# Attention summed by parts, in pairs of query tiles, and eight squares before the last expert block

## The chip, the cores and the metric

One core of a Trainium2 chip runs the whole program. The time is the device time of one execution in microseconds. Engines are named as the profile names them: PE is TensorE (PEld its weight loads), DVE VectorE, ACT ScalarE, POOL GpSimd, SP SyncE, which issues most DMAs.

## What is computed

One layer of a decoder trunk over 2048 tokens of width 1024: a token mixing (gated chunks and attention), a cross-attention to a memory, a mixture of experts and a last norm. The change touches the attention of the mixing and the last norm.

```python
def stick_breaking_attention(q, k, v):
    ...
        z = jnp.einsum('bhqd,bhkd->bhqk', qi, kh).astype(jnp.float32) * scale
        strict = key_pos[None, :] < q_pos[:, None]
        log_1mb = jnp.where(strict, jax.nn.log_sigmoid(-z), 0.0)
        after = lax.cumsum(log_1mb, axis=3, reverse=True) - log_1mb
        a = jnp.where(strict, jnp.exp(jax.nn.log_sigmoid(z) + after), 0.0)
        return jnp.einsum('bhqk,bhkd->bhqd', a.astype(vh.dtype), vh)
...
        x = x + hierarchical_moe(h, w_group[l], b_group[l], w_router[l], b_router[l], w1[l], w3[l], w2[l])
    return rmsnorm(x, norm_final)
```

Every query t breaks a stick backwards over the keys before it. With left(s) the product of sigmoid(-z) over the keys from s up to t, a weight is a(s) = left(s+1) - left(s), and the output is the sum of a(s) v(s).

## The kernel before

The program is a row of stages; `attend_stick` (from line 634) is the attention. It has four pairs of heads, 16 query tiles of 128 and four chunks of 512 keys. A *unit* is one tile's scores against one chunk for one head (`side`) of a pair; a tile's first chunk, the one with its own diagonal, makes its *head* units, which have 128, 256, 384 or 512 keys, and the chunks below have 512. There are 320 units, 80 a pair of heads, ordered by pair, tile, chunk downwards, side. Two units of both sides make a *step*.

Each engine runs its own list, and semaphores join them. In one step TensorE computes the scores into `z_ps` (four PSUM banks, lines 738 to 755), then the transposes of the step before the last (`turn_pair`, line 757, into the one buffer `t_ps`), then the product of values and weights of the step before that (`gather_values`, line 768, into `o_ps`). The transposes wait for `wait_copies(pe, n - 2)`, that is until ScalarE has copied the transposes before them out of `t_ps`. ScalarE turns scores into sigmoids in place (line 799), copies transposes to `weight_t` (line 807) and finished tiles out of `o_ps` (line 813). VectorE scans a unit's sigmoids from `z_ps` into a row `left` (line 838); scores wait for scans, since these free the banks. GpSimd subtracts neighbours of `left` to make the weights (line 704), which TensorE transposes. SyncE loads q, k and v per pair (lines 707 to 734): chunk 0 of k and v has two buffers, the others one, which are loaded again as their last readers finish.

At the program's end `run_experts` (from line 2200) works through blocks of tokens. `Finish` (from line 2093) then normalizes 16 tiles of 128 rows in groups of four: `square` on ScalarE, `mean` on VectorE, `root` (a power) on GpSimd, `scale` on VectorE, `store` on SyncE; the rows of the last two blocks are fetched, added and put out apart. ScalarE takes four squares before it scales the last block's output (`square_first`, line 2411).

Of the kernel before, what the change touches and what calls it, by code (L numbers as in the profile page):

```python
# [15 lines left out]
P = 128  # L16
BANK = 512
# [568 lines left out]
class StickLoads:  # L586
# [15 lines left out]
    def other_chunks(self, s):  # L602
        self.k_other = s.sbuf("k_other", [P, self.chunks - 1, 2, BANK], F32R)
        self.v_other = s.sbuf("v_other", [P, self.chunks - 1, self.per, 2 * self.head_dim])

# [3 lines left out]
    def values(self, pair, c):  # L609
        return self.v_other[:, c - 1] if c else self.v_first[:, pair % 2]  # L610

# [22 lines left out]
def attend_stick(nc, within, qt, kt, v, loads, out_loads, ident, rows_of, above, yb_t):  # L634
# [19 lines left out]
    SLOTS, W_SLOTS, T_SLOTS, LEFTS = 4, 8, 6, 4  # L654
    HALF = P // 2
    halves = [slice(0, HALF), slice(HALF, P)]
    T_AT, AV_AT, OUT_AT = 4, 6, 7

    with ExitStack() as stack:
# [3 lines left out]
        any_row = s.sbuf("any_row", [P, BANK])  # L663
        left = s.sbuf("left", [P, LEFTS, tokens + 1])
        weight = s.sbuf("weight", [P, W_SLOTS, BANK])
# [5 lines left out]
        left_set = s.sem("left_set")  # L671
        z_done, leave_done, scanned, weight_done = (s.sem(n) for n in ("z_done", "leave_done", "scanned", "weight_done"))
# [5 lines left out]
        def past(n):  # L678
            return n // 2 + 1

# [8 lines left out]
        with nc.Block() as block:  # L689
            @block.gpsimd  # L690
            def _(pool):
                nc.gpsimd.memset(left[:, :, P::P], 1.0).then_inc(left_set, 1)
                nc.gpsimd.memset(any_row[:], 1.0).then_inc(left_set, 1)
                pool.wait_ge(left_set, 2)
                for n, (pair, i, c, side, keys, head_of_tile, _) in enumerate(units):
                    if pair and i < LEFTS // 2 and head_of_tile and side == 0:
                        pool.wait_ge(weight_done, n)
                        nc.gpsimd.memset(left[:, 2 * i:2 * i + 2, (i + 1) * P::P], 1.0).then_inc(left_set, 1)
                        pool.wait_ge(left_set, 2 + (pair - 1) * (LEFTS // 2) + i + 1)
                    pool.wait_ge(scanned, n + 1)  # L700
                    if n >= W_SLOTS:
                        pool.wait_ge(t_done, (n - W_SLOTS) // 2 + 1)
                    row = left[:, (2 * i + side) % LEFTS]
                    nc.gpsimd.tensor_tensor(weight[:, n % W_SLOTS, 0:keys], row[:, c * BANK + 1:c * BANK + keys + 1],  # L704
                                            row[:, c * BANK:c * BANK + keys], ALU.subtract).then_inc(weight_done, 1)

            @block.sync
            def _(sp):
                for c in range(1, chunks):
                    loads.load_k(sp, kt, 0, c)  # L710
                    loads.load_q(sp, qt, 0, c)
                    loads.load_v(sp, v, 0, c)
                for pair in range(pairs - 1):
                    if pair:
                        sp.wait_ge(av_done, past(pair * per_pair - 1))
# [7 lines left out]
                    loads.load_v(sp, v, pair + 1, 0)  # L723
                    for g in range(chunks - 1):
# [7 lines left out]
                    for c in range(chunks - 1, 0, -1):  # L732
                        sp.wait_ge(av_done, past(last_of[(pair, tiles - 1, c)]))
                        loads.load_v(sp, v, pair + 1, c)

            @block.tensor
            def _(pe):
                def scores(n):
# [4 lines left out]
                    wait_past(pe, scanned, n + 2 - SLOTS)  # L743
# [13 lines left out]
                def turn_pair(n):  # L757
# [3 lines left out]
                    for unit in (n, n + 1):  # L761
                        pe.wait_ge(weight_done, unit + 1)
# [1850 lines left out]
```

## Time and profile before

| | us |
|---|---|
| three runs | 2547.68, 2548.67, 2550.94 |
| median | 2548.67 |
| the profiled execution | 2550.09 |
| its span in the trace | 2548.2 |

The span leaves out 1.9 us around the traced instructions. The mean granted clock of TensorE is 0.982 of 2.4 GHz. Times in the rows count from the span's start; a row of a timeline merges neighbouring instructions of one line (x is their number) and may be followed by the idle time of its engine before it and what ended that. A product of fp32 operands stands as two matmul records.

### The profile page before, as it was taken

How to read it: one execution, taken by the hardware profiler on the slowest of the kernel's cores; microseconds unless marked ns; L12 is line 12 of the kernel's file. 1: busy time of each engine (PE TensorE's matmuls, PEld its weight loads, DVE VectorE, ACT ScalarE, POOL GpSimd, SP SyncE). 2: the span in 40 equal slices, each digit the busy share in tenths (PEclk: the TensorE clock that was granted, in tenths of full speed). 3: DMA queues.
4: the chain of work that ended last, by engine and by line, in shares of the span. 5: the costliest groups of instructions: out<-in, count | busy, mean ns of one | idle time of the engine just before them, and what ended most of it. 6: DMA issues, size and time to landing. Idle time of an engine off the chain costs nothing. (4 is left out here: it accounts for less than half of the span.)

```text
span 2548.2 us, 46051 instructions
## 1 busy us (share of the span) xinstructions
PE 2436.3 (96%) x15690; PEld 2024.1 (79%) x15691; DVE 1435.3 (56%) x1843; ACT 1186.4 (47%) x2115; POOL 548.8 (22%) x654
## 2 busy tenths in 40 slices
PE   9999999999999999999999999799999999999992
PEld 7888888777777788887888888688877888888882
DVE  5221344598898844444343434758988655565654
ACT  5221211387887611233232321447877645465643
POOL 1000011377777400000000000012222211112112
PEclk9999999999999999999999999899999999999996
DMA  7443322304210143423232322549999765586758
GB/s 264 149 149 117 107 87 112 100 31 175 76 36 23 50 158 104 190 63 98 92 116 91 106 84 91 193 150 386 388 380 364 259 229 204 192 289 202 282 176 307
DMA packets 146480, 424.76 MB, mean 167 GB/s; under 512 B 22602, under 2 KB 31306, under 8 KB 145328
## 3 DMA queue, kind: packets, MB, share of 16 engines
q1 hardware_dynamic: 131952, 387.93, 41.3%
q0 software_dynamic: 14400, 35.05, 5.7%
q8 instruction: 89, 1.46, 0.2%
q14 instruction: 39, 0.32, 0.0%
HBM read 339.65 MB, written 100.66 MB: 173 GB/s over the span
## 5 line engine op out<-in xcount | busy, mean ns | idle before, releaser
L1899 DVE TENSOR_TENSOR moe_w_lo<-moe_w_lo_raw,moe_w_hi (+1 forms) x256 | 298.5, 1221 | 61.1 <-ACT moe_w_hi L1895 55.4
L704 POOL TENSOR_TENSOR stick_weight<-stick_left 128x512 f32<-128x512 f32 (+3 forms) x320 | 288.5, 911 | 87.1 <-DVE stick_left L838 71.3
L1895 ACT CAST moe_w_hi<-moe_w_lo_raw (+1 forms) x256 | 255.3, 1052 | 51.5 <-DMA moe_w_lo_raw<-in_w 26.1
L838 DVE TENSOR_TENSOR_SCAN stick_left<-stick_z_ps,stick_left,stick_any_row 128x512 f32<-128x512 f32 x192 | 236.1, 1270 | 28.4 <-ACT stick_z_ps L799 26.7
L799 ACT ACTIVATE stick_z_ps<-stick_z_ps 128x512 f32<-128x512 f32 (+3 forms) x320 | 168.2, 536 | 62.5 <-PE stick_z_ps L747 45.9
L77 PE MATMUL exp_g_ps<-moe_w_hi,exp_x_hi 128*128 x376 | 151.7, 404 | 11.1 <-DVE exp_x_lo L2429 11.1
L807 ACT COPY stick_weight_t<-stick_t_ps 128x512 f32<-128x512 f32 (+3 forms) x320 | 152.0, 531 | 12.9 <-PE stick_t_ps L765 11.8
L77 PE MATMUL proj_z_ps<-proj_w_hi,proj_h_hi 128*128 128x512 f32 x384 | 151.8, 395 | 2.5 <-DVE proj_h_lo L411 2.5
L2453 DVE TENSOR_TENSOR moe_w_lo<-moe_w_lo_raw,moe_w_hi 128x1024 f32 (+1 forms) x128 | 148.2, 1221 | 8.8 <-ACT moe_w_hi L2409 8.8
L77 PE MATMUL exp_y_ps<-moe_w_hi,exp_h_hi 128*128 128x512 f32 x376 | 150.4, 400 | 2.3 <-DVE exp_h_lo L2449 2.3
L79 PE MATMUL proj_z_ps<-proj_w_hi,proj_h_lo 128*128 128x512 f32 x384 | 150.1, 391 | 0.0
L78 PE MATMUL proj_z_ps<-proj_w_lo,proj_h_hi 128*128 128x512 f32 x384 | 150.0, 391 | 0.0
L79 PE MATMUL exp_g_ps<-moe_w_hi,exp_x_lo 128*128 x376 | 147.5, 392 | 0.0
L78 PE MATMUL exp_g_ps<-moe_w_lo,exp_x_hi 128*128 x376 | 147.1, 391 | 0.0
L79 PE MATMUL exp_y_ps<-moe_w_hi,exp_h_lo 128*128 128x512 f32 x376 | 147.0, 391 | 0.0
L78 PE MATMUL exp_y_ps<-moe_w_lo,exp_h_hi 128*128 x376 | 146.7, 390 | 0.0
L79 PE MATMUL exp_u_ps<-moe_w_hi,exp_x_lo 128*128 x376 | 146.6, 390 | 0.0
L77 PE MATMUL exp_u_ps<-moe_w_hi,exp_x_hi 128*128 x376 | 146.3, 389 | 0.0
L78 PE MATMUL exp_u_ps<-moe_w_lo,exp_x_hi 128*128 x376 | 146.3, 389 | 0.0
L2409 ACT CAST moe_w_hi<-moe_w_lo_raw 128x1024 fp32r (+1 forms) x128 | 127.0, 1066 | 3.9 <-DMA moe_w_lo_raw<-in_w 3.9
L2375 ACT CAST exp_x_hi<-exp_x_ps 128x512 fp32r<-128x512 f32 x96 | 51.5, 588 | 152.3 <-PE exp_x_ps L2485 152.3
L2400 ACT ACTIVATE exp_y<-exp_y_ps,all_slot_gates 128x512 f32<-128x512 f32 x94 | 59.6, 687 | 128.6 <-PE exp_y_ps L79 122.9
(318 smaller groups left out, 5646.8 us busy)
## 6 DMA issues: line engine op xcount, KB each, us to landing
moe_w_lo_raw<-in_w SPq DMA_DIRECT2D x384, 512.0 KB, 12.9
proj_w_lo_raw<-in_w_in SPq DMA_DIRECT2D x40, 256.0 KB, 6.3
proj_xs<-in_x SPq DMA_DIRECT2D x16, 512.0 KB, 4.5
qt_scratch<-proj_qk_out SPq DMA_DIRECT2D x16, 512.0 KB, 2.9
kt_scratch<-proj_qk_out SPq DMA_DIRECT2D x16, 512.0 KB, 2.8
mix_q<-qt_scratch SPq DMA_DIRECT2D x16, 512.0 KB, 5.5
mix_out_xs<-in_x SPq DMA_DIRECT2D x16, 512.0 KB, 4.4
x_scratch<-mix_out_xs SPq DMA_DIRECT2D x16, 512.0 KB, 3.0
```

The lines of the kernel that those rows point to most:

```text
L77: pe.matmul(out, left_hi, right_hi, start=first, stop=False)
L78: pe.matmul(out, left_hi, right_lo, start=False, stop=False)
L79: return pe.matmul(out, left_lo, right_hi, start=False, stop=last)
L704: nc.gpsimd.tensor_tensor(weight[:, n % W_SLOTS, 0:keys], row[:, c * BANK + 1:c * BANK + keys + 1], row[:, c * BANK:c * BANK + keys], ALU. ...
L799: nc.scalar.activation(z, z, ACT.Sigmoid, scale=-1.0).then_inc(leave_done, 1)
L807: last = nc.scalar.copy(kept(n, half, blocks), turned(half, blocks))
L838: nc.vector.tensor_tensor_scan(row[:, c * BANK:c * BANK + keys][:, ::-1], back, any_row[:, 0:keys], start, ALU.mult, ALU.bypass).then_inc( ...
L1895: nc.scalar.copy(self.w13_hi[:, self.w13_at(e, i)], self.w13_raw[:, self.w13_at(e, i)]).then_inc(self.w13_cut, 1)
L1899: ops.tensor_tensor(self.w13_lo[:, self.w13_at(e, i)], self.w13_raw[:, self.w13_at(e, i)], as_f32(self.w13_hi[:, self.w13_at(e, i)]), ALU. ...
L2400: last = nc.scalar.activation(y_sb[:, part * BANK:(part + 1) * BANK], y_ps[:, part * BANK:(part + 1) * BANK], ACT.Copy, scale=slot_gates[: ...
L2409: nc.scalar.copy(w2_hi[:, i], w2_raw[:, w2_at(e, i)]).then_inc(w2_cut, 1)
L2453: nc.vector.tensor_tensor(w2_lo[:, w2_at(e, i)], w2_raw[:, w2_at(e, i)], as_f32(w2_hi[:, i]), ALU.subtract).then_inc(w2_ready, 1)
```

## The change

The sum of a(s) v(s) is summed by parts: it becomes minus the sum of left(s) (v(s) - v(s-1)) and an edge term. So GpSimd's subtraction per unit goes, TensorE transposes `left` itself, and instead the values are replaced by their differences, once per pair of heads and chunk: SyncE loads the values a second time, shifted by one row (`load_above`, into `v_above`, one buffer for chunk 0 and one for all others), and GpSimd cuts (`cut_values`): a masked copy of the values to `edges` and two subtractions. Units are ordered by pairs of tiles, so that the units of four (two tiles, two sides) share a chunk and its values; `gather_values` does these four at once, with 256 moving columns, every second step. For a head group one more block is multiplied with the edges, against a row of ones for the first tile (`fill_ones`). Sigmoids go to a buffer of three slots in SBUF, `kept_share`, from which the scan reads; scores now wait for sigmoids, sigmoids for scans.

At the end ScalarE squares eight tiles instead of four before the last output, VectorE scales the first group before the second group's mean, and GpSimd takes the second root ahead of fetching the late rows.

```diff
     for pair in range(pairs):
-        for i in range(tiles):
-            for c in range(i // per, -1, -1):
-                keys = (i % per + 1) * P if c == i // per else BANK
-                for side in range(2):
-                    units.append((pair, i, c, side, keys, c == i // per, c == 0))
+        for first in range(0, tiles, 2):
+            for c in range(first // per, -1, -1):
+                for i in (first, first + 1):
+                    keys = (i % per + 1) * P if c == i // per else BANK
+                    for side in range(2):
+                        units.append((pair, i, c, side, keys, c == i // per, c == 0))
...
-    SLOTS, W_SLOTS, T_SLOTS, LEFTS = 4, 8, 6, 4
+    SLOTS, K_SLOTS, T_SLOTS, LEFTS = 4, 3, 8, 4
...
-    T_AT, AV_AT, OUT_AT = 4, 6, 7
+    T_AT, AV_AT, OUT_AT = 4, 8, 9
...
+                def cut_values(at):
+                    pair, c = turns[at]
+                    pool.wait_ge(loads.v_loaded[c], 16 * (pair + 1))
+                    nc.gpsimd.affine_select(out=loads.edges(pair, c), in_=loads.values(pair, c), compare_op=ALU.not_equal, fill=0.0,
+                                            base=1 - P, pattern=[[0, per], [0, 2 * head_dim]], channel_multiplier=1).then_inc(edge_set, 1)
+                    pool.wait_ge(edge_set, at + 1)
+                    pool.wait_ge(loads.above_loaded[1 if c else 0], loads.above_count(pairs, pair, c))
+                    nc.gpsimd.tensor_tensor(loads.edges(pair, c), loads.edges(pair, c), loads.above(c), ALU.subtract).then_inc(edge_cut, 1)
+                    nc.gpsimd.tensor_tensor(loads.values(pair, c), loads.values(pair, c), loads.above(c), ALU.subtract).then_inc(v_cut, 1)
...
+                for at in range(chunks):
+                    cut_values(at)
+                for pair in range(pairs):
+                    for n in range(pair * per_pair, (pair + 1) * per_pair, 4):
+                        if units[n][5]:
+                            fill_ones(n)
+                        if pair < pairs - 1 and n == pair * per_pair + per_pair // 2 // 4 * 4:
+                            cut_values(turns.index((pair + 1, 0)))
+                    if pair < pairs - 1:
+                        for c in range(chunks - 1, 0, -1):
+                            cut_values(turns.index((pair + 1, c)))
...
-                    wait_past(pe, scanned, n + 2 - SLOTS)
+                    wait_past(pe, leave_done, n + 2 - SLOTS)
...
-                            last = nc.tensor.matmul(o_ps[cut, i % 2, 0:P], loads.values(pair, c)[:, b, cut], weight_t[:, (n + side) % T_SLOTS, b],
-                                                    start=head_of_tile and b == 0, stop=end_of_tile and b == blocks - 1)
+                            of = (n + side) % T_SLOTS
+                            last = nc.tensor.matmul(o_ps[cut, at, 0:2 * P], loads.values(pair, c)[:, b, cut],
+                                                    weight_t[:, of:of + 3:2, b].rearrange("p i a q -> p i (a q)"),
+                                                    start=head_of_tile and b == 0, stop=end_of_tile and not head_of_tile and b == blocks - 1)
+                    if head_of_tile:
+                        pe.wait_ge(ones_set, (pair * tiles + i) // 2 + 1)
...
-                    if n >= AV_AT:
+                    if n >= AV_AT and n % 4 == 0:
                         gather_values(n - AV_AT)
...
-                    nc.scalar.activation(z, z, ACT.Sigmoid, scale=-1.0).then_inc(leave_done, 1)
+                    wait_past(act, scanned, n + 1 - K_SLOTS)
+                    nc.scalar.activation(kept_share[:, n % K_SLOTS, 0:keys], z, ACT.Sigmoid, scale=-1.0).then_inc(leave_done, 1)
...
-                for g in range(1, len(finish.groups())):
+                finish.root(nc, pool, half, 1)
+                finish.fetch(nc, 2, finish.late, 1)
+                for g in range(2, len(finish.groups())):
...
-                    for n in range(4):
+                    for n in range(2 * finish.GROUP):
...
-                for g in range(1, groups):
+                finish.scale(nc, dve, 0)
+                finish.mean(nc, dve, 1)
+                for g in range(2, groups):
```

GpSimd at the start of the attention, before: it fills two constants and goes on to the weights, unit by unit.

```order
L692 MEMSET stick_left 128x4x16
L693 MEMSET stick_any_row 128x512
L704 TENSOR_TENSOR stick_weight<-stick_left 128x128 [waits stick_scanned,stick_left_set]
L704 TENSOR_TENSOR stick_weight<-stick_left 128x128 [waits stick_scanned]
L704 TENSOR_TENSOR stick_weight<-stick_left 128x256 [waits stick_scanned] x2
```

And in the changed kernel, from the second of the four chunks on (`stick_v_above` holds the shifted values, `stick_weight_t` receives the ones):

```order
L738 AFFINE_SELECT stick_e_other<-stick_v_other 128x512 [waits mix_v_loaded1]
L742 TENSOR_TENSOR stick_e_other<-stick_e_other,stick_v_above 128x512 [waits stick_above_loaded1,stick_edge_set]
L743 TENSOR_TENSOR stick_v_other<-stick_v_other,stick_v_above 128x512
L738 AFFINE_SELECT stick_e_other<-stick_v_other 128x512 [waits mix_v_loaded2]
L742 TENSOR_TENSOR stick_e_other<-stick_e_other,stick_v_above 128x512 [waits stick_above_loaded1,stick_edge_set]
L743 TENSOR_TENSOR stick_v_other<-stick_v_other,stick_v_above 128x512
L738 AFFINE_SELECT stick_e_other<-stick_v_other 128x512 [waits mix_v_loaded3]
L742 TENSOR_TENSOR stick_e_other<-stick_e_other,stick_v_above 128x512 [waits stick_above_loaded1,stick_edge_set]
L743 TENSOR_TENSOR stick_v_other<-stick_v_other,stick_v_above 128x512
L749 MEMSET stick_weight_t 128x2x128 x2
```

The ones for the first tiles stand behind the cuts of all four chunks; later those of a pair's first tile stand, in the same way, behind the cuts of its chunks 3, 2 and 1.

SyncE before, from the last of the nine loads at the stage's start to the end of the first pair of heads:

```order
L621 DMA stick_v_other<-v_scratch 128x4x128
L616 DMA mix_k_first<-kt_scratch 128x2x512 [waits mix_v_loaded0,mix_k_loaded0]
L621 DMA mix_v_first<-v_scratch 128x4x128
L625 DMA mix_q<-qt_scratch 128x2x512 [waits stick_z_done] x3
L616 DMA stick_k_other<-kt_scratch 128x2x512 [waits stick_z_done] x3
L625 DMA mix_q<-qt_scratch 128x2x512 [waits stick_z_done]
L621 DMA stick_v_other<-v_scratch 128x4x128 [waits stick_av_done] x3
```

SyncE in the changed kernel, from the same load on:

```order
L648 DMA stick_v_other<-v_scratch 128x4x128
L632 DMA stick_v_above<-v_scratch 128x4x128
L632 DMA stick_v_above<-v_scratch 128x4x128 [waits stick_v_cut,stick_edge_cut] x2
L643 DMA mix_k_first<-kt_scratch 128x2x512 [waits mix_v_loaded0,mix_k_loaded0]
L648 DMA mix_v_first<-v_scratch 128x4x128
L635 DMA stick_v_above<-v_scratch 127x128 [waits stick_v_cut,stick_edge_cut]
L636 DMA stick_v_above<-v_scratch 128x3x128
L652 DMA mix_q<-qt_scratch 128x2x512 [waits stick_z_done] x3
L643 DMA stick_k_other<-kt_scratch 128x2x512 [waits stick_z_done] x3
L652 DMA mix_q<-qt_scratch 128x2x512 [waits stick_z_done]
L648 DMA stick_v_other<-v_scratch 128x4x128 [waits stick_av_done]
L632 DMA stick_v_above<-v_scratch 128x4x128 [waits stick_v_cut,stick_edge_cut]
```

Each shifted load but the first waits for the cut before it, and at a pair's end the values of chunks 3, 2 and 1 alternate with shifted loads that wait in the same way.

TensorE among full units, before (one step; `stick_t_ps` are transposes, `stick_o_ps` is the gather, `stick_z_ps` the scores):

```order
L765 MATMUL stick_t_ps<-all_ident,stick_weight 128x64 [waits stick_weight_done,stick_copied]
L765 MATMUL stick_t_ps<-all_ident,stick_weight 128x64 x7
L765 MATMUL stick_t_ps<-all_ident,stick_weight 128x64 [waits stick_weight_done]
L765 MATMUL stick_t_ps<-all_ident,stick_weight 128x64 x7
L779 MATMUL stick_o_ps<-stick_weight_t,stick_v_other 64x128 [waits stick_copied]
L779 MATMUL stick_o_ps<-stick_weight_t,stick_v_other 64x128 x7
L747 MATMUL stick_z_ps<-stick_k_other,mix_q 128x512 [waits stick_scanned]
L747 MATMUL stick_z_ps<-stick_k_other,mix_q 128x512 x5
```

The same place in the changed kernel, two steps:

```order
L828 MATMUL stick_t_ps<-all_ident,stick_left 128x64 [waits stick_scanned,stick_copied]
L828 MATMUL stick_t_ps<-all_ident,stick_left 128x64 x7
L828 MATMUL stick_t_ps<-all_ident,stick_left 128x64 [waits stick_scanned]
L828 MATMUL stick_t_ps<-all_ident,stick_left 128x64 x7
L808 MATMUL stick_z_ps<-mix_k_first,mix_q 128x512 [waits stick_leave_done]
L808 MATMUL stick_z_ps<-mix_k_first,mix_q 128x512 x5
L828 MATMUL stick_t_ps<-all_ident,stick_left 128x64 [waits stick_scanned,stick_copied]
L828 MATMUL stick_t_ps<-all_ident,stick_left 128x64 x7
L828 MATMUL stick_t_ps<-all_ident,stick_left 128x64 [waits stick_scanned]
L828 MATMUL stick_t_ps<-all_ident,stick_left 128x64 x7
L844 MATMUL stick_o_ps<-stick_weight_t,stick_v_other 64x256 [waits stick_copied]
L844 MATMUL stick_o_ps<-stick_weight_t,stick_v_other 64x256 x7
```

Between two sets of transposes there now stands either scores alone or a gather of four units and scores; each set still waits for the copies of the one before.

## Rows read from the trace of the kernel before

**Rows 1.** Windows: stretch, length, busy us (instructions) per engine, clock, DMA share, GB/s

```profile
484.00:864.50 380.50, 364.25 (x5568) 290.73 (x5568) 331.32 (x320) 303.88 (x705) 290.04 (x328) 0.99 0.22 72
```

**Rows 2.** Timeline of TensorE among full units: start, length, what, count

```profile
666.13 0.96 PE L747 MATMUL stick_z_ps<-stick_k_other,mix_q 64*128 64x512 f32 x6
666.93 0.66 PE L765 MATMUL stick_t_ps<-all_ident,stick_weight 64*128 64x64 f32 x16
667.52 1.09 PE L779 MATMUL stick_o_ps<-stick_weight_t,mix_v_first 128*64 128x128 f32 x16
668.54 0.97 PE L747 MATMUL stick_z_ps<-mix_k_first,mix_q 64*128 64x512 f32 x6
```

**Rows 3.** Groups of VectorE, shapes kept apart: count, busy us, mean ns, idle before

```profile
L838 DVE TENSOR_TENSOR_SCAN stick_left<-stick_z_ps,stick_left,stick_any_row 128x512 f32<-128x512 f32 x192 | 236.1, 1270 | 28.4 <-ACT stick_z_ps L799 26.7
```

**Rows 4.** Waits in the attention stage: us in total, times, longest

```profile
PEld stick_z_ps L747 <- DVE stick_left L838: 28.9, 79, 1.2
...
PE stick_z_ps L747 <- DVE stick_left L838: 11.9, 28, 1.0
```

**Rows 5.** Timeline of SyncE: the last q load of two pairs

```profile
669.54 0.36 SPq L625 DMA_DIRECT2D mix_q<-qt_scratch  x1
...
763.16 0.36 SPq L625 DMA_DIRECT2D mix_q<-qt_scratch  x1
```

**Rows 6.** Timeline of SyncE at the stage's start: the last of nine loads

```profile
490.23 0.67 SPq L621 DMA_DIRECT2D stick_v_other<-v_scratch  x1
```

**Rows 7.** Landing of v loads: issued 484 to 496, 582, 671 to 676

```profile
DMA to landing us min/median/max: 7.0/8.8/10.0
...
DMA to landing us min/median/max: 2.7/2.7/2.7
...
DMA to landing us min/median/max: 2.8/4.0/4.0
```

**Rows 8.** Groups of GpSimd, shapes kept apart

```profile
L704 POOL TENSOR_TENSOR stick_weight<-stick_left 128x512 f32<-128x512 f32 x224 | 232.8, 1039 | 78.3 <-DVE stick_left L838 63.8
...
L704 POOL TENSOR_TENSOR stick_weight<-stick_left 128x128 f32<-128x128 f32 x32 | 12.1, 397 | 2.2 <-DVE stick_left L838 2.0
```

**Rows 9.** Timeline of TensorE at the stage's start

```profile
484.17 0.55 PE L747 MATMUL stick_z_ps<-mix_k_first,mix_q 64*128 64x128 f32 x6 [1.71 <-PEq L191]
...
492.84 1.12 PE L779 MATMUL stick_o_ps<-stick_weight_t,mix_v_first 128*64 128x128 f32 x8
```

**Rows 10.** Windows at the stage's start

```profile
494.00:496.00 2.00, 2.00 (x20) 1.60 (x22) 0.42 (x1) 0.57 (x2) 0.70 (x2) 0.50 1.08 368
```

**Rows 11.** Timeline of TensorE: fp32 products of 256 columns, cross-attention

```profile
1113.86 3.40 PE L1680 MATMUL cross_z_ps<-kv_key_t,cross_wq_t 128*128 128x256 f32 x15
```

**Rows 12.** Timeline of TensorE and ScalarE: a set of transposes and its copies

```profile
701.69 0.75 PE L765 MATMUL stick_t_ps<-all_ident,stick_weight 64*128 64x64 f32 x16
...
702.48 1.07 ACT L807 COPY stick_weight_t<-stick_t_ps 128x512 f32<-128x512 f32 x2
```

**Rows 13.** Timeline of GpSimd at the end

```profile
2501.69 1.05 POOL L2168 TENSOR_TENSOR all_end_stat<-all_end_stat,all_half 128x4 f32<-128x4 f32 x1 [3.49 <-DVE all_end_stat L2162]
...
2512.95 2.02 POOL L2168 TENSOR_TENSOR all_end_stat<-all_end_stat,all_half 128x4 f32<-128x4 f32 x1 [4.57 <-DVE all_end_stat L2162]
```

**Rows 14.** End: timelines of VectorE and ScalarE; squares and landing of eight tiles

```profile
2512.77 4.87 DVE L2173 SCALAR_TENSOR_TENSOR all_end_hi<-all_end_hi,all_end_stat,all_end_gains 128x1024 f32<-128x1024 f32 x4
...
2506.63 1.27 ACT L2400 ACTIVATE exp_y<-exp_y_ps,all_slot_gates 128x512 f32<-128x512 f32 x2 [5.72 <-POOLq L2349]
...
L2154 ACT ACTIVATE all_end_junk<-all_end_hi x8: 1055/1056/1077, 2496.0 to 2511.5; 128x1024 bf16<-128x1024 f32 x8
L2154 ACT ACTIVATION_READ_ACCUMULATOR all_end_junk<-all_end_hi x8: 186/187/210, 2497.0 to 2512.5; 128x1 f32 x8
...
DMA to landing us min/median/max: 3.3/7.9/16.3
```

**Rows 15.** Windows at the end

```profile
2518.00:2522.00 4.00, 0.00 (x0) 0.00 (x0) 4.00 (x4) 3.73 (x7) 1.88 (x1) 0.50 1.02 410
```

More of the change, by code:

```diff
@@ L610, in values, with edges, above, turns @@
         return self.v_other[:, c - 1] if c else self.v_first[:, pair % 2]
+    def edges(self, pair, c):
+        return self.e_other[:, c - 1] if c else self.e_first[:, pair % 2]
+    def above(self, c):
+        return self.v_above[:, 1 if c else 0]
+    def turns(self, pairs):
+        return [(0, c) for c in range(self.chunks)] + [(pair, c) for pair in range(1, pairs) for c in [0, *range(self.chunks - 1, 0, -1)]]
+    def above_count(self, pairs, pair, c):
+        at = self.turns(pairs).index((pair, c))
+        return 32 * (pair + 1) if c == 0 else 16 * sum(of > 0 for _, of in self.turns(pairs)[:at + 1])
+    def load_above(self, sp, v, pair, c):
+        d, cut = self.head_dim, slice(2 * pair * self.head_dim, 2 * (pair + 1) * self.head_dim)
+        if c:
+            sp.dma_start(self.above(c), v[c * BANK - 1:(c + 1) * BANK - 1, cut].rearrange("(n p) d -> p n d", p=P)
+                         ).then_inc(self.above_loaded[1], 16)
+        else:
+            sp.dma_start(self.above(c)[1:P, 0], v[0:P - 1, cut]).then_inc(self.above_loaded[0], 16)
+            sp.dma_start(self.above(c)[:, 1:self.per], v[P - 1:BANK - 1, cut].rearrange("(n p) d -> p n d", p=P)
+                         ).then_inc(self.above_loaded[0], 16)
     def rows(self, side):
@@ L691, in _ @@
             def _(pool):
[L692 to L705, printed above, removed]
+                nc.gpsimd.memset(loads.above(0)[0:1, 0], 0.0).then_inc(row_set, 1)
@@ L712, in _ @@
                     loads.load_v(sp, v, 0, c)
+                for c in range(1, chunks):
+                    load_above(sp, 0, c)
                 for pair in range(pairs - 1):
                     if pair:
-                        sp.wait_ge(av_done, past(pair * per_pair - 1))
+                        sp.wait_ge(av_done, gathered(pair * per_pair - 1))
                     if pair == 1:
@@ L732, in _ @@
                     for c in range(chunks - 1, 0, -1):
-                        sp.wait_ge(av_done, past(last_of[(pair, tiles - 1, c)]))
+                        sp.wait_ge(av_done, gathered(last_of[(pair, tiles - 1, c)]))
                         loads.load_v(sp, v, pair + 1, c)
+                        load_above(sp, pair + 1, c)
             @block.tensor
@@ L761, in turn_pair @@
                     for unit in (n, n + 1):
-                        pe.wait_ge(weight_done, unit + 1)
-                        for b in range(units[n][4] // P):
+                        pe.wait_ge(scanned, unit + 1)
+                        _, i, c, side, keys, _, _ = units[unit]
+                        for b in range(keys // P):
+                            at = c * BANK + b * P
                             for half, cut in enumerate(halves):
-                                last = nc.tensor.transpose(t_ps[:, half, unit % 2, b], weight[cut, unit % W_SLOTS, b * P:(b + 1) * P], ident[cut, cut])
+                                last = nc.tensor.transpose(t_ps[:, half, unit % 2, b], left[cut, (2 * i + side) % LEFTS, at:at + P], ident[cut, cut])
                     last.then_inc(t_done, 1)
@@ L820, in _ @@
                     w = n - OUT_AT
-                    if w >= 0 and w % 2 == 1 and units[w][6]:
+                    if w >= 0 and w % 4 == 0 and units[w][6]:
                         put_out(w)
```

62 lines of the change are left out of this document (45 added, 17 removed).

## The prediction

> **What bounds the kernel now.** First the stretches: the change rewrites the attention stage, 484.0 to 864.5 us. There TensorE is busy for 364 of 380.5 us, VectorE 331, ScalarE 304, GpSimd 290 [rows 1]. Four engines in step: shares don't say which ends last, so I read TensorE's timeline where only full units run. Two units (one step) are scores 0.80 us, transposes 0.59, gather 1.02, and the next scores begin at once: 2.41 us [rows 2]. Two scans of 1.27 us that overlap a little fit beside that [rows 3]. So TensorE bounds the full steps. GpSimd's subtractions, nearly all of its 290 us [rows 1], set nothing there; what TensorE waits for elsewhere is a score bank that a scan still holds, 28.9 + 11.9 us in the stage [rows 4]. One pair of heads takes 763.16 - 669.54 = 93.62 us, between the q loads that its last scores release [rows 5]: 24 full steps make 57.8, so the 16 steps at the heads of tiles take 35.8.
>
> **The start: a wait that wasn't there.** GpSimd must cut the values of all four chunks before it writes its first row of ones, and TensorE's first gather waits for that row. The cuts wait for shifted values that all come through one buffer. Chunk 1's are issued behind nine loads, and the last of these is issued at 490.23 and takes 10.0 us [rows 6, 7]: landed 500.2. The nine, six of 512 KB and three of 256, land within 16.2 us of the stage's start, 1.08 per 256 KB; chunk 0's shifted values now go ahead of them and chunk 1's behind, so 500.2 + 2.2 = 502.4. Then twice: two subtractions (1.04 us each, as this shape takes in the old subtraction [rows 8]), 0.1 us for SyncE, and a quiet load of 2.7 us [rows 7]. So 502.4 + 2.1 = 504.5; + 2.8 + 2.1 = 509.4; + 2.8 + 2.1 = 514.3; + 0.4 for the row of ones (a subtraction of a quarter of the shape's columns takes 0.40 [rows 8]) = 514.7. TensorE stands there from about 493: in the trace the gather at this place begins at 492.84 and takes 1.1 us [rows 9], so the next scores start at 493.9. After the edge product these start at about 515.5 instead: **+21.6 us**. The z banks, freed earlier, hide none of it, since TensorE takes its instructions in order. Ends: +17 (loads as short as they get) and +24.
>
> **The boundaries of the pairs.** The same chain stands there thrice: the ones for a new pair's first tile come, on GpSimd, after the cuts of chunks 3, 2 and 1, whose loads SyncE issues behind the last q load. From the last scores of a pair: q and v issued, v of chunk 3 landed after 4.7 us (0.7 to issue, 4.0 to land where three follow one another [rows 7]); a masked copy, priced as a subtraction of its shape, and two subtractions, 3.1 with what lies between: 7.9; the next shifted load, 2.8, and its subtractions: 12.8; once more: 17.7; ones: 18.0. TensorE, from the same scores, has 1.7 us left of its cycle, 5.0 for the last full group, 4.3 for the small head group behind it (cycles as below) and 1.0 to the edge product: 12.0. It stands 6.0 us each time (4 to 8): **+18**.
>
> **Clock.** In the trace TensorE idles for 1.71 us before this stage [rows 9], and behind that the granted clock is 0.50, that is 1.2 instead of 2.4 GHz, still at 494 to 496 [rows 10], though the engine is busy for most of it. I expect such a dip after each of the four stalls. One of 10 us costs 5 while TensorE bounds; I take 2 at each boundary, where the work before was dense, and 1.5 at the start, where before has its dip too: **+7.5** (0 to 20). The Trainium skill, TensorE: Matmul & The Clock Gate, "What's actually happening", says the same: throttled is the default, and activity releases it.
>
> **The steady cycle.** The order of TensorE is now, for four units: transposes, gather of four, scores, transposes, scores. A gather's moving columns double. Products of 256 fp32 columns come some 0.216 us apart (fifteen in 3.40, of which the last one's own length is 0.38 by estimate [rows 11]: 3.02 / 14); the old gather's sixteen of 128, two side by side, take 1.02. So the new one takes 0.15 + 8 x 0.216 = 1.88 against 2.04 for two old ones, and the work of a full group is 2 x 0.80 + 2 x 0.59 + 1.88 = 4.66, against 4.82. But the transposes have one PSUM buffer, and each waits for ScalarE's copies of the ones before: copies start 0.79 us after the transposes and take 1.07 [rows 12], so 1.92 from one set to the next. Before, gather and scores (2.41 in all) cover that. Now one of two intervals holds gather and scores, 0.59 + 1.88 + 0.80 = 3.27, and the other only 0.59 + 0.80 = 1.39, which the wait stretches to 1.92. A full group among full ones takes 3.27 + 1.92 = 5.19. The three in a pair that follow a small head group, whose gather is shorter, take about 4.35, the other nine 5.0 to 5.3: 59.4 for the twelve against 57.8, **+1.6 per pair, +6.4 in all**. Heads: freeing banks by ScalarE can give back all of rows 4's waits (40.8 / 4 = 10.2 per pair), the edge product adds 2 x 0.216 us to each of eight tile pairs (3.5) and the wait for copies recurs; I take 0, ends -6.7 and +3.5 per pair. The scans (4 x 1.27 at most, overlapped) fit into 5.19; the sigmoids' new place in SBUF, fewer put-outs and the longer reach of the weight slots are covered by that cycle, and cost up to it if it falls to 4.66.
>
> **GpSimd beside the scans.** In the tail GpSimd's power of 128x4 takes 1.05 us while VectorE idles and 2.02 while VectorE multiplies two SBUF tiles [rows 13]. The changed scan reads both inputs from SBUF, before only one; each cut at a boundary may stretch by up to 1 us, or hold a scan. I add 1.5 per boundary: **+4.5** (0 to 15). This is the Trainium skill's rule (SBUF — State Buffer, "Who interferes with whom"): a VectorE instruction with two SBUF inputs contends with a GpSimd instruction that reads SBUF. No run here shows it for a scan.
>
> **The tail.** ScalarE idles 5.72 us before its last scaled outputs at 2506.63 [rows 14], and four squares of 1.24 us (1056 + 187 ns [rows 14]) fit there but for the last tile's load, one of which takes 16.3 us [rows 14], to 2506.2 or so: the outputs go back by 0.9 us, beside other work. VectorE's first multiplications can then begin by 2508 instead of at 2512.77 [rows 14], and the work behind them moves up by up to 4.8. On GpSimd the fetch of the late rows waits behind one more power, 2 us, still landing before VectorE wants it. But the stores share DMA engines that are full at this time, 1.02 [rows 15]; of 4.8 I take **-2.5** (0 to -4.8).
>
> **Sum** against the profiled execution's own 2550.1: +21.6 + 18 + 7.5 + 6.4 + 4.5 - 2.5 = +55.5, so 2605.6; the median of the three runs lies 1.4 lower: **2604**.
>
> **Rivals.** (a) TensorE never waits for copies or banks: 12 x (4.66 - 4.82) - 6.7 = -8.6 per pair, -34 in all. For it: the copies lag only if ScalarE starts them late, and the bank waits are real [rows 4]. Against: 1.92 is made of rows. The stalls stay, at 7 per boundary since TensorE comes earlier: 21.6 + 21 + 7.5 + 4.5 - 34 - 2.5 = +18, 2568 as profiled, 2567. (b) Faster: as (a), and the ones are there when wanted. This decides below 12 us from the last scores, and needs the shifted loads to land in about 1 us each, or beside the other loads; then only some 8 us of the start remain: -34 + 8 - 2.5 = -28, 2521. Nothing in rows 7 goes that low. (c) The chains are longer: each cut pays 1 us of contention (+15 instead of 4.5), the clock stays low for 10 us after every stall (+20 instead of 7.5), heads pay +3.5 per pair: +55.5 + 10.5 + 12.5 + 14 = +92, 2641. (d) Stalls and gains cancel, between (a) and (b): within 0.2%.
>
> **How the numbers follow.** Forecast 0.62, (a) 0.20, (c) 0.10, (b) 0.05, (d) 0.03. The forecast's own terms spread from 2585 to 2625; (a) at 2567 is to lie inside, so 2562; above, half of (c): 2630. Left out: (b), (d), part of (c) and the lower half of (a)'s spread. Faster or slower by over 0.2% (5 us, about what a measurement of this kernel can tell from no change): faster 0.05, same 0.03, slower 0.92.
>
> **What would show it.** The stage should end near 922 instead of 864.5. TensorE idle for some 20 us until about 514, ended by GpSimd's fill at line 749, and three idles of 5 to 8 us a pair apart; a granted clock of 0.50 after each. Full groups 5.2 us apart, with transposes waiting for ScalarE's copies; if the period is 4.7, (a) holds. GpSimd's subtractions above 1.1 us beside scans show the contention. In the tail the first multiplications begin before 2508 plus the shift. A first gather that waits for no fill would make the prediction wrong outright.

## The result, and the profile after

| | before | changed |
|---|---|---|
| median, us | 2548.18 | 2617.52 |
| all runs | 2547.16 to 2550.94 | 2615.50 to 2617.99 |
| the profiled execution | 2550.09 | 2615.50 |
| its span | 2548.2 | 2613.8 |
| attention, first scores to the next stage's first product | 484.17 to 865.00 | 483.24 to 933.18 |
| end, last product of TensorE to the end of the span | 45.5 | 42.5 |

The ratio is 1.0269, 95% interval 1.0251 to 1.0287: slower by 69 us, where 2604 (+55) was forecast. The stage of attention has grown from 380.8 to 449.9 us, by 69.1; the medians differ by 69.3. The two profiled executions differ by 65.4, mostly since in them the end is 3.0 us shorter.

The stage in the windows of the changed kernel (columns as in [rows 1]):

```profile
483.20:933.20 450.00, 358.76 (x4545) 241.72 (x4545) 349.55 (x320) 299.76 (x674) 70.52 (x82) 0.92 0.22 70
```

Against [rows 1] TensorE is busy for 5.5 us less, GpSimd's 290 are 70 and VectorE's 331 are 350; but TensorE now stands idle for 91 us instead of 16. What it waited for, in the same stretch of the changed kernel (us in total, times, longest):

```profile
PEld stick_t_ps L828 <- ACT stick_weight_t L882: 59.9, 78, 1.3
...
PE stick_o_ps L852 <- POOL stick_weight_t L749: 47.8, 4, 19.7
...
PE stick_t_ps L828 <- ACT stick_weight_t L882: 33.5, 74, 1.2
...
PE stick_z_ps L808 <- DMA mix_q<-qt_scratch: 6.4, 1, 6.4
```

Four waits for GpSimd's ones take 47.8 us, 74 waits of transposes for ScalarE's copies 33.5, one load of q 6.4. The waits for scans [rows 4] are gone. Here is the first of the four, on TensorE's timeline and, below, on GpSimd's, as an answer to [rows 9]:

```profile
493.57 0.90 PE L808 MATMUL stick_z_ps<-stick_k_other,mix_q 64*128 64x128 f32 x6 [6.43 <-DMA mix_q<-qt_scratch]
...
495.28 1.12 PE L844 MATMUL stick_o_ps<-stick_weight_t,mix_v_first 128*64 128x256 f32 x4
516.13 1.12 PE L852 MATMUL stick_o_ps<-stick_weight_t,stick_e_first 128*64 128x256 f32 x4 [19.73 <-POOL stick_weight_t L749]
517.18 1.01 PE L808 MATMUL stick_z_ps<-stick_k_other,mix_q 64*128 64x256 f32 x6
```

```profile
502.46 1.26 POOL L742 TENSOR_TENSOR stick_e_other<-stick_e_other,stick_v_above 128x512 f32<-128x512 f32 x1 [7.39 <-DMA stick_v_above<-v_scratch]
503.68 1.26 POOL L743 TENSOR_TENSOR stick_v_other<-stick_v_other,stick_v_above 128x512 f32<-128x512 f32 x1
504.89 0.63 POOL L738 TENSOR_SCALAR_AFFINE_SELECT stick_e_other<-stick_v_other 128x512 f32<-128x512 f32 x1
507.96 1.26 POOL L742 TENSOR_TENSOR stick_e_other<-stick_e_other,stick_v_above 128x512 f32<-128x512 f32 x1 [2.43 <-DMA stick_v_above<-v_scratch]
...
515.76 0.56 POOL L749 MEMSET stick_weight_t<- 128x256 f32 x2
```

The chain is the forecast one: shifted load, two subtractions, the next shifted load through the same buffer, and the ones behind all of it. At the first boundary of pairs, on SyncE the last q load is issued at 601.53; then GpSimd:

```profile
607.07 1.09 POOL L738 TENSOR_SCALAR_AFFINE_SELECT stick_e_other<-stick_v_other 128x512 f32<-128x512 f32 x1 [21.52 <-DMA stick_v_other<-v_scratch]
...
614.39 2.09 POOL L742 TENSOR_TENSOR stick_e_other<-stick_e_other,stick_v_above 128x512 f32<-128x512 f32 x1 [2.00 <-DMA stick_v_above<-v_scratch]
...
620.76 1.26 POOL L742 TENSOR_TENSOR stick_e_other<-stick_e_other,stick_v_above 128x512 f32<-128x512 f32 x1 [2.24 <-DMA stick_v_above<-v_scratch]
...
623.18 0.56 POOL L749 MEMSET stick_weight_t<- 128x256 f32 x2
```

TensorE arrives at 614.24 and stands for 9.31 us; at the other two boundaries for 9.08 and 9.71. A group with a full gather, TensorE, in place of [rows 2]:

```profile
598.01 0.71 PE L828 MATMUL stick_t_ps<-all_ident,stick_left 64*128 64x64 f32 x16 [0.42 <-ACT stick_weight_t L882]
598.66 1.95 PE L844 MATMUL stick_o_ps<-stick_weight_t,stick_v_other 128*64 128x256 f32 x16
600.53 0.96 PE L808 MATMUL stick_z_ps<-mix_k_first,mix_q 64*128 64x512 f32 x6
601.33 0.66 PE L828 MATMUL stick_t_ps<-all_ident,stick_left 64*128 64x64 f32 x16
...
603.15 0.71 PE L828 MATMUL stick_t_ps<-all_ident,stick_left 64*128 64x64 f32 x16 [0.70 <-ACT stick_weight_t L882]
```

From transposes to transposes it takes 3.32 us over the gather and 1.82 over scores alone: 5.14. (These scores alone are a short unit's; over full ones, from 591.05 to 592.87, it is 1.82 as well, as the copies set it.)

### The profile page after: what moved, and what is told of

It reads as the page before. It is cut to its first block and busy times, and to the rows that moved or that the text cites. A ratio compares the mean times of both kernels' runs of the same rounds, so it can differ in the third digit from the quotient of the medians.

```text
span 2613.8 us, 43760 instructions
## 1 busy us (share of the span) xinstructions
PE 2430.2 (93%) x14666; PEld 1973.5 (76%) x14667; DVE 1453.2 (56%) x1843; ACT 1182.3 (45%) x2083; POOL 326.1 (12%) x407
## 5 line engine op out<-in xcount | busy, mean ns | idle before, releaser
L911 DVE TENSOR_TENSOR_SCAN stick_left<-stick_kept_share,stick_left,all_ident 128x512 f32<-128x512 f32 x192 | 232.8, 1264 | 11.1 <-ACT stick_kept_share L874 10.8
L874 ACT ACTIVATE stick_kept_share<-stick_z_ps 128x512 f32<-128x512 f32 (+3 forms) x320 | 168.9, 557 | 73.7 <-PE stick_z_ps L814 39.5
L911 DVE TENSOR_TENSOR_SCAN stick_left<-stick_kept_share,all_ident 128x128 f32<-128x128 f32 (+3 forms) x128 | 120.5, 975 | 84.8 <-PE stick_t_ps L828 67.7
L77 PE MATMUL exp_g_ps<-moe_w_hi,exp_x_hi 128*128 x376 | 151.7, 403 | 11.8 <-DVE exp_x_lo L2503 11.5
L828 PEld LDWEIGHTS stick_t_ps<-all_ident,stick_left 64*128 64x128 f32 x2176 | 86.9, 142 | 68.6 <-ACT stick_weight_t L882 59.9
L828 PE MATMUL stick_t_ps<-all_ident,stick_left 64*128 64x64 f32 x2176 | 101.3, 230 | 34.5 <-ACT stick_weight_t L882 33.5
```

The lines of the kernel that those rows point to most:

```text
L77: pe.matmul(out, left_hi, right_hi, start=first, stop=False)
L828: last = nc.tensor.transpose(t_ps[:, half, unit % 2, b], left[cut, (2 * i + side) % LEFTS, at:at + P], ident[cut, cut])
L874: nc.scalar.activation(kept_share[:, n % K_SLOTS, 0:keys], z, ACT.Sigmoid, scale=-1.0).then_inc(leave_done, 1)
L911: nc.vector.tensor_tensor_scan(row[:, c * BANK:c * BANK + keys][:, ::-1], back, ident[:, 0:1].broadcast_to([P, keys]), start, ALU.mult, AL ...
```

## The experiments

**Ones early.** GpSimd no longer writes the rows of ones behind all cuts. At the start it writes one row behind each cut, in turn; at a boundary it writes the first row ahead of the cuts of chunks 3, 2 and 1 and the second behind the first of them.

```diff
-                for at in range(chunks):
-                    cut_values(at)
+                        for at in range(chunks):
+                            cut_values(at)
+                            fill_ones(heads[0][at])
...
                     if pair < pairs - 1:
-                        for c in range(chunks - 1, 0, -1):
-                            cut_values(turns.index((pair + 1, c)))
+                        fill_ones(heads[pair + 1][0])
+                        cut_values(turns.index((pair + 1, 3)))
+                        fill_ones(heads[pair + 1][1])
+                        cut_values(turns.index((pair + 1, 2)))
+                        cut_values(turns.index((pair + 1, 1)))
```

> The changed kernel, but GpSimd writes a row of ones as soon as the cut that its own tiles need is done, at the start and at each pair's boundary, instead of behind all cuts. Theory (the four long idles of TensorE are this order of GpSimd, and nothing else is late there): the idle of 19.7 us at the start and those of 9.3, 9.1 and 9.7 go, and with them the half clock behind them, some 8 us: 2617.5 - 48 - 8 = 2562, if later cuts are ready when their tiles come (each of them up to 3 us late would leave 2574). Rival (the loads of shifted values through one buffer are the limit, so the same waits come back one tile pair later at the cut of the next chunk): about half of it, 2590. Rival (the idles hide work of VectorE and ScalarE that then ends last): 2600.

Measured: 2583.92, 34 us less; the stage shrinks by 34.9. It came between theory and first rival. TensorE's longest wait for ones, at the start, and its wait for cut values at the first boundary:

```profile
505.06 0.91 PE L857 MATMUL stick_o_ps<-stick_weight_t,stick_e_first 128*64 128x256 f32 x4 [4.10 <-POOL stick_weight_t L749]
...
612.12 1.12 PE L849 MATMUL stick_o_ps<-stick_weight_t,stick_v_other 128*64 128x256 f32 x4 [2.31 <-POOL stick_v_other L743]
```

So the order was the larger part: the waits for ones and cuts fall from 47.8 to 11.8 us. Part of the order is still there, which the expectation overlooked: two pairs of tiles share a chunk, so the second row of ones at the start needs no cut but chunk 0's, and stands behind chunk 1's (the wait of 4.10). At the boundaries the chain of loads and cuts comes back, smaller, at the next chunk. The 8 us for the clock did not come on top.

**Gathers in two halves.** Two key blocks per step instead of four every second step.

```diff
-                    for b in range(blocks):
+                    for b in range(blocks)[2 * part:2 * part + 2]:
...
-                    if n >= AV_AT and n % 4 == 0:
-                        gather_values(n - AV_AT)
+                    if n >= AV_AT:
+                        gather_values((n - AV_AT) // 4 * 4, n % 4 // 2)
```

> The changed kernel, but a gather of four units is taken in two halves of two key blocks each, one in every step, with the same 256 moving columns, so that work stands between every two sets of transposes. Theory (one of two intervals is stretched to 1.92 us by the wait for ScalarE's copies): a full group goes from 5.14 to 4.7 us, 12 full groups a pair, 48 in all, -21 us; the boundaries' chain of cuts gives back some of it, as TensorE arrives there earlier: 2600. Rival (VectorE's four scans set the period, at about 1.26 us each): 5.05, -4 us, 2613. Rival (the loop is no faster since the halves wait for each other): 2617.

Measured: 2590.87, 27 us less, where the theory had 2600. One step on TensorE and the start of the next:

```profile
591.51 0.66 PE L828 MATMUL stick_t_ps<-all_ident,stick_left 64*128 64x64 f32 x16
592.10 1.08 PE L844 MATMUL stick_o_ps<-stick_weight_t,stick_v_other 128*64 128x256 f32 x8
593.11 0.96 PE L808 MATMUL stick_z_ps<-mix_k_first,mix_q 64*128 64x512 f32 x6
593.91 0.65 PE L828 MATMUL stick_t_ps<-all_ident,stick_left 64*128 64x64 f32 x16
```

And what is left of the transposes' waits for copies in its stage:

```profile
PE stick_t_ps L828 <- ACT stick_weight_t L884: 0.3, 2, 0.2
```

These waits fall from 33.5 to 0.3 us; a step is 2.40 us, a group 4.80. So the wait came from the uneven work between two sets of transposes. But 4.80 is only 0.02 less than two old steps: half a gather takes 1.01 us, as long as an old gather of two units [rows 2]. From the end of one stall to the next a pair takes 92.4 to 93.9 us instead of 97.7 to 98.6, about what a whole pair took before [rows 5]. With the last pair, from its stall to the next stage (86.0 instead of 94.5), this makes 23 us in the four pairs, near the theory's 21; the rest of the 27 lies in the stalls and the start.

**Both at once.** 

> Both edits at once: ones written early, gathers in two halves. Theory (the two are separate losses): -56 and -21, 2540, below the kernel before (2548). Rival (with the stalls gone the stage is bound by VectorE's scans, 4 x 1.26 a group): -56 and -4, 2557. Rival (the cuts' chain comes back a tile pair later): 2575.

Measured: 2563.70, ratio 1.0064 (1.0047 to 1.0081), between the second and the third of the expected times. The two losses are largely separate, 34 + 27 = 61 of which 54 add up. TensorE still stood 4.94 us at the start and 2.6 to 2.9 at each boundary.

**The end's change alone, on the kernel before.** 

> The kernel before with the end's change alone: eight squares before the last output, the first group's scale before the second mean, the second root ahead of the late rows. Theory (the end's change is separate from the attention; in the trace of the changed kernel the end after TensorE's last product is 3.0 us shorter): 2548.2 - 3.0 = 2545.2. Rival (the gain at the end of the changed kernel comes from another state of the DMA queues): 2548.

Measured: 2548.72 against 2548.88, ratio 0.9995 (0.9986 to 1.0005): nothing, the rival's time. VectorE's first and last multiplications and GpSimd's last scatters there:

```profile
2502.75 4.87 DVE L2173 SCALAR_TENSOR_TENSOR all_end_hi<-all_end_hi,all_end_stat,all_end_gains 128x1024 f32<-128x1024 f32 x4 [1.17 <-POOL all_end_stat L2168]
...
2531.29 1.28 DVE L2173 SCALAR_TENSOR_TENSOR all_end_again<-all_end_again,all_end_stat,all_end_gains 128x1024 f32<-128x1024 f32 x1 [0.45 <-POOL all_end_stat L2168]
```

```profile
2537.59 1.05 POOL L2195 DMA_INDIRECT out_x<-all_end_again,all_end_rows  x1 [6.33 <-DMA out_x<-exp_end_x]
2541.82 0.97 POOL L2195 DMA_INDIRECT out_x<-all_end_again,all_end_rows  x1 [3.18 <-DMA out_x<-all_end_again,all_end_rows]
```

The first multiplications start 10.0 us earlier than in [rows 14], the last ones 5.2 (2536.49 before), the first scatter 1.3 (2538.90 before), since it waits 6.33 us for the tiles' stores instead of 2.44. The end waits for the stores.

**TensorE busy while it waits.** Products that nobody reads, of the same shape, ahead of the wait for a pair's first ones; the kernel's own work is unchanged.

```diff
+                    if head_of_tile and i == 0:
+                        for again in range(60 if pair == 0 else 36):
...
+                            nc.tensor.matmul(o_ps[cut, 1 - at, 2 * P:4 * P], loads.values(pair, c)[:, 0, cut],
```

> The changed kernel, but while TensorE waits for a pair's first row of ones it multiplies the same gather operands into a half of a PSUM bank that nobody reads: 60 products at the start, 36 (7.8 us at 0.216 us each) at each of the three boundaries. The waits themselves stay. Theory (the half clock behind each stall is owed to the idle, and lies on the path): the granted clock stays at full behind the three boundaries, where 3.2, 2.2 and 3.1 us of TensorE's time were lost, and rises earlier at the start (3.7 lost, of which some 2 come back): 2617.5 - 10 = 2607. Rival (the clock falls for another reason, or TensorE's loss there is covered by VectorE and ScalarE): 2617. Rival (the products outlast the wait, at half clock to begin with): up to 2625.

Measured: 2616.58, 0.9 us less, which is within the noise: the rival's time. The stretch behind the first boundary, in the changed kernel and here:

```profile
624.00:628.00 4.00, 4.00 (x38) 2.70 (x36) 0.69 (x1) 2.02 (x5) 0.31 (x1) 0.50 1.02 415
```

```profile
624.00:628.00 4.00, 3.60 (x50) 2.22 (x45) 2.58 (x4) 3.06 (x8) 0.00 (x0) 1.00 1.03 422
```

The granted clock stays at 1.00 behind two boundaries, so the dip is owed to the idle (behind the start and the second boundary, where the products ended 7.1 and 3.2 us early, it fell). But the stage is only 2.9 us shorter. 2.2 of them come behind the third boundary, where no wait lies ahead: from its stall to the next stage it takes 92.3 us instead of 94.5. Behind the first boundary TensorE comes to the next gather before a stall 1.8 us sooner (96.1 us instead of 98.0), and waits as much longer there: the chain from the last q load to the ones took 23.7 us instead of 21.4, GpSimd's wait for the last shifted load 3.84 of them instead of 2.26.

**Scans from PSUM.** Sigmoids in place again, scores wait for scans.

```diff
-                    wait_past(pe, leave_done, n + 2 - SLOTS)
+                    wait_past(pe, scanned, n + 2 - SLOTS)
...
-                    back = kept_share[:, n % K_SLOTS, 0:keys][:, ::-1]
+                    back = z_ps[:, n % SLOTS, 0:keys][:, ::-1]
```

> The changed kernel, but sigmoids are written in place in PSUM again, the scan reads them there, and scores wait for scans. Theory (a scan with both inputs in SBUF slows GpSimd's cuts): the cuts beside scans, up to 2.18 us now, come back to the 1.26 that they take alone, a boundary's chain shortens by some 2 us (-6 in all); scores waiting for scans cost what the kernel before had there, up to 40 us in the stage: 2617.5 - 6 + 20 = 2631, between 2612 and 2650. Rival (the cuts are slow for another reason, such as loads that write to SBUF): they stay at up to 2.2 us, 2637. Rival (banks limit nothing, since the copies' wait does): 2612.

Measured: 2618.97, 1.5 us more, which is within the noise. GpSimd's groups in the stage of the changed kernel, and then with scans from PSUM:

```profile
L743 POOL TENSOR_TENSOR stick_v_other<-stick_v_other,stick_v_above 128x512 f32<-128x512 f32 x12 | 17.7, 1479 | 0.0
...
L738 POOL TENSOR_SCALAR_AFFINE_SELECT stick_e_other<-stick_v_other 128x512 f32<-128x512 f32 x12 | 10.4, 865 | 66.6 <-DMA stick_v_other<-v_scratch 66.6
```

```profile
L743 POOL TENSOR_TENSOR stick_v_other<-stick_v_other,stick_v_above 128x512 f32<-128x512 f32 x12 | 15.2, 1264 | 0.0
...
L738 POOL TENSOR_SCALAR_AFFINE_SELECT stick_e_other<-stick_v_other 128x512 f32<-128x512 f32 x12 | 7.6, 634 | 66.3 <-DMA stick_v_other<-v_scratch 66.3
```

All cuts now take what they take alone, so it was the scans that slowed them: the theory's first half. In this kernel it buys nothing. The chain from the last q load to the edge product becomes 1.4 and 1.3 us shorter at two boundaries, but 0.8 longer at the third, where a shifted load keeps GpSimd waiting for 4.33 us instead of 2.03. And the waits on TensorE change places: 16.5 us for scans to free banks and 15.0 for copies, where it was 33.5 for copies alone.

**A second buffer for shifted values.** On both edits at once: two buffers in turn for the upper chunks' shifted values, so that loads run ahead; at the start k and q of chunk 1 first, and the second row of ones ahead of chunk 1's cut. Then the same with scans from PSUM.

```diff
-        self.v_above = s.sbuf("v_above", [P, 2, self.per, 2 * self.head_dim])
+        self.v_above = s.sbuf("v_above", [P, 3, self.per, 2 * self.head_dim])
...
-            if same:
-                wait_cut(sp, *same[-1])
+            if len(same) > (c > 0):
+                wait_cut(sp, *same[-2 if c else -1])
```

> Ones early and gathers in two halves, and besides: a second buffer for the shifted values of the upper chunks, so that their loads run ahead of the cuts; at the start the second row of ones ahead of the second chunk's cut, k and q of chunk 1 ahead of chunk 0's shifted values, and each chunk's shifted values right behind its values (edges of chunk 0 get one buffer instead of two for room). Theory (what is left of the stalls, 4.9 and 3.7 us at the start and 2.6 to 2.9 at each boundary with some 5 us of half clock, is the chain of loads and cuts): 2563.7 - 18 = 2546, near the kernel before. Rival (GpSimd's cuts at 2.1 us each beside scans are too long by themselves): 2555. Rival (the rest is TensorE's own work, edge products and shorter gathers): 2563.

> The same as the kernel with a second buffer for shifted values, but with sigmoids in place in PSUM and scans from there. Theory (contention lengthens the cuts, so without it the boundaries have no wait left; scores wait for scans at heads as in the kernel before): 2546 - 3 + 6 = 2549. Rival (waits for banks at heads cost the whole 10 us per pair that the kernel before had): 2580.

Measured: 2553.17 with scans from SBUF, ratio 1.0019 (1.0009 to 1.0029), and 2542.31 with scans from PSUM, ratio 0.9976 (0.9965 to 0.9987). The first lies between its theory and first rival, the second is 7 us below its theory. The boundaries have no stall for ones or cuts left in either. The 10.9 us between them is the price of the sigmoids' place in SBUF, once no stall hides it: VectorE is busy for 355.7 us in the stage with it and 328.4 without, GpSimd for 79.5 and 59.5. VectorE's scans of 512 keys in the first kernel and in the second (the second row of each is head units, from a pair's start on beside GpSimd's cuts too):

```profile
L928 DVE TENSOR_TENSOR_SCAN stick_left<-stick_kept_share,stick_left,all_ident 128x512 f32<-128x512 f32 x192 | 239.1, 1316 | 4.0 <-ACT stick_kept_share L891 4.0
L928 DVE TENSOR_TENSOR_SCAN stick_left<-stick_kept_share,all_ident 128x512 f32<-128x512 f32 x32 | 43.9, 1412 | 0.0
```

```profile
L926 DVE TENSOR_TENSOR_SCAN stick_left<-stick_z_ps,stick_left,all_ident 128x512 f32<-128x512 f32 x192 | 229.5, 1264 | 4.5 <-ACT stick_z_ps L889 4.3
L926 DVE TENSOR_TENSOR_SCAN stick_left<-stick_z_ps,all_ident 128x512 f32<-128x512 f32 x32 | 38.7, 1220 | 6.2 <-ACT stick_z_ps L889 5.3
```

The edit also puts four banks in place of three slots, but the time is lost beside the cuts. Where no cut runs (640 to 675) a full unit's scan takes 1263 ns on average in the first kernel and 1265 in the second; beside the cuts behind the first boundary (587 to 599 in the first, 583 to 594 in the second) a head unit of 512 keys takes 1.90 and 1.21. From sigmoid to sigmoid the first 16 units of each pair but the first, the ones that meet the cuts, take 20.3 to 20.4 us in the first kernel and 16.7 in the second; the other 64 take 73.4 to 73.5 and 73.9.

**The start again, and the old end.** On the faster of the two: chunk 0's shifted values loaded first again and the values cut ahead of the edges; and, apart from that, the end as it was before.

> The kernel with a second buffer for shifted values and scans from PSUM (2542.3), but at the start chunk 0's shifted values are loaded first again, and GpSimd cuts the values ahead of the edges, so that a gather waits for the values alone. Theory (the 4.7 us that the first gather waits there hang on the load of chunk 0's shifted values, and one subtraction of 1.26 lies behind it): the gather's wait goes, some 2 us come back as a wait for k and q of chunk 1: 2542.3 - 2.5 = 2540. Rival (loads share the same engines, whatever their order, so one wait takes the other's place): 2542.

> The kernel with a second buffer for shifted values and scans from PSUM (2542.3), with the end as it was before: four squares, the first scale behind the second mean, the second root behind the fetch of the late rows. Theory (the change of the end is worth what the changed kernel's trace shows behind TensorE's last product, 42.5 instead of 45.5 us): 2545. Rival (it is worth nothing, as it was on the kernel before, since the stores end last): 2542.

Measured: 2538.53, ratio 0.9964 (0.9950 to 0.9978), the fastest of all and 1.5 below its theory; and 2542.71 with the old end, ratio 0.9977 (0.9968 to 0.9986), the rival's time. In the first the gather waits no more, and TensorE's one long wait in the stage is 4.22 us for q:

```profile
492.27 0.91 PE L821 MATMUL stick_z_ps<-stick_k_other,mix_q 64*128 64x128 f32 x6 [4.22 <-DMA mix_q<-qt_scratch]
...
493.99 1.12 PE L857 MATMUL stick_o_ps<-stick_weight_t,mix_v_first 128*64 128x256 f32 x4
```

## Why the prediction was right in its direction, and which terms were off

The forecast was +55.5 us: +58.0 in the stage, which grew by 69.1, and -2.5 at the end. The mechanism named as the largest, ones that wait for cuts, is the one that the trace and "ones early" show. All parts of the stage came out larger than forecast, so the errors added up instead of cancelling.

| term | forecast | measured |
|---|---|---|
| start | +21.6 | +24.2 |
| boundaries, with contention | +18 + 4.5 | +28.1 |
| clock, steady cycle and heads | +7.5 + 6.4 | +16.8, the rest of the 69.1 |
| end | -2.5 | -3.0 in the profiled execution, nothing by the medians |

- *Start.* The scores behind the first gather start 33.9 us into the stage, before 9.7. The first dependent cut started at 502.46, forecast 502.4; but the stage began 0.9 us earlier than before, so counted from there the load was 1.0 late (19.2 instead of 18.2). The pace of the cuts was off too: a subtraction takes 1.26 us here, not the 1.04 of [rows 8], so the ones came at 516, not at 514.7.
- *Boundaries.* This term was mis-sized most, by 5.6 us. At the first of them TensorE arrived 12.7 us behind the last q load, as forecast (12.0), but the ones took 22.0, not 18.0: the values landed 5.5 us behind it instead of 4.7, the six subtractions take 0.22 more each, and those beside scans up to 2.18. The contention was forecast to be 1.5 a boundary; "scans from PSUM" shows that it is there, at 1.48 us a subtraction on average against 1.26, and that without it two of the chains are 1.4 and 1.3 us shorter. The boundaries cost 9.4 each, with both terms 7.5 were forecast.
- *Clock.* The dips came as forecast, 0.50 behind each stall, and in the two places where "TensorE busy while it waits" takes them away they had cost 1.8 and 2.2 us; 2 were forecast for each. What the dip of the start costs was not measured. The forecast added such losses to the waits; one of the two came back, the other was waited out at the next boundary. The rule of the Trainium skill (TensorE: Matmul & The Clock Gate, "What's actually happening"), that the slow clock is the default and activity lifts it, agrees: 0.50 against 1.00 in the two rows of that experiment.
- *Steady cycle and heads.* A full group takes 5.14, forecast 5.19, of 3.32 and 1.82 for 3.27 and 1.92. The step that failed is "I take 0" for the heads. From the end of one stall to the next a pair takes 97.7 to 98.6 us, on average 4.5 more than before; less some 2 for the dip that is 2.5 a pair, where the full groups were given 1.6, so the heads cost about 1 us a pair (an estimate from these rows, as no run measures them alone). Transposes wait for copies at the heads too (the 0.70 us above stands behind a short head unit), and freeing the banks gave nothing back, since another wait took the place of theirs: rows 4's waits are gone, 33.5 us for copies are there.
- *End.* That the multiplications would start early was right; they start 10.0 us earlier, not 4.8, as the first group now waits for its own root alone. That 2.5 us of it would be kept was not: alone it is worth 0.2, and undone on the faster kernel 0.4, neither clear of noise. In the profiles of these runs the changed end takes 42.5 to 45.5 us and the old one 44.0 and 45.5, so the 3.0 above shows nothing by itself.
- *Rivals.* (a) needed pairs of 85.0 us, a period of 4.66 and 6.7 back at the heads. Even without the copies' wait a group takes 4.80, and in the fastest run a pair takes 90.5 (between two last q loads, as in [rows 5]), so this gain of 34 us was not to be had. (b) fell with the four stalls. Of (c), the chains were longer, by about half of what it added, and the heads paid about a third of its 3.5 a pair; the clock did not stay low for 10 us, it is 1.00 again in 630 to 632, behind the stall that ends at 623.55.

## What to carry to other kernels

When work is moved from a per-unit loop to a once-per-buffer preparation, look at what stands behind that preparation in its engine's own list: here fills of 0.3 us behind three or four cuts held TensorE for 47.8 us. A wait that goes away frees time only up to the next one on the same engine; ask for each single buffer (one bank of transposes, one tile of shifted values) which interval between its writers has become short. Before an input is moved to SBUF, see who else reads SBUF at that moment: with its stalls gone, the same kernel was 10.9 us faster with its scans reading PSUM.

## What was not expected of the hardware

A GpSimd subtraction of 128x512 fp32 takes 1.26 us with inputs from two tiles and its output in place of one, with nothing beside it; the old one, whose inputs were one tile shifted by a column, takes 1.04. What makes the difference was not tried. Beside scans with two SBUF inputs it takes up to 2.20, and the scans get slower too: in the kernel with the second buffer a head unit of 512 keys takes 1.41 on average instead of 1.22, and 1.90 beside the cuts behind the first boundary. The Trainium skill's rule on this (SBUF — State Buffer, "Who interferes with whom") is that a VectorE instruction with two SBUF inputs contends with a GpSimd instruction that reads SBUF. These runs agree, for a scan, and here both sides of the pair pay: with the scan's first input in PSUM, cuts and scans overlap at 1.26 to 1.30 and 1.20 to 1.28 us.
